# Streaming encoder trunk: loads spread over two queues, an own buffer for convolved values, a new order of the first loads, and the last store in parts

### Which function is being tuned?

```python
def conv_pool_mixer(h, w_in, dw_w, dw_b, ln_g, ln_b, pool_w, pool_scale, w_out):
    z = h @ w_in
    a = z[..., :512] * sigmoid(z[..., 512:1024]);  u = z[..., 1024:]
    a = causal_depthwise_conv(a, dw_w, width=31) + dw_b
    a = silu(layernorm(a, ln_g, ln_b))
    d = trailing_mean(u, windows=(2, 4, 8, 16), one per group of 128) - u
    p = per_group_matmul(d, pool_w) * pool_scale
    return concat(a, p) @ w_out

h = x
h = h + conv_pool_mixer(rmsnorm(h), ...)       # layer 0
h = h + (silu(n @ w1) * (n @ w3)) @ w2         # n = rmsnorm(h)
h = h + hgrn2_mixer(rmsnorm(h), ...)           # layer 1: 8 heads, 128x128 state
h = h + (silu(n @ w1) * (n @ w3)) @ w2
y = rmsnorm(h)
```

### Which lines change?

Matrix loads and the store of the half block that ends behind the start of the next block move from SyncE's to ScalarE's queue. The convolved values of the second half go to the buffer `tmp`. The first transfers are ordered anew, with own semaphores. The last store is cut into four parts. Some sums of squares and transposes take another place in TensorE's order.

```diff
+            cv_of = lambda s: tmp if s else cv
...
# TensorE: out_proj, ffn sums
                             if l == 0 and s == 0 and mo >= 4:
                                 pool_map(m, mo - 4, 1, 6 + mo % 2)
-                            if mo >= 2:
+                            if l == 0 and s == 0:
+                                for c in range(2 * mo - 10, 2 * mo - 8) if mo >= 5 else ():
+                                    norm_sum((m, "ffn", l, s), c, 4)
+                            elif mo >= 2:
                                 norm_sum((m, "ffn", l, s), mo - 2, 4 + s)
...
# TensorE: recurrence of a state block
+                            transposes(m, u - 2)
                             heads(i, m, u, 0, 1)
-                            transposes(m, u - 2)
...
# ScalarE: inputs
+                        if after_full(m) and p == 0:
+                            w.wait_ge(cw_out, 7)
+                            w.wait_ge(n_hn, m, "mix", 0, 1, 7)
+                            conv_weights_in(m, 4)
+                        if after_state(m) and p == 3:
+                            w.wait_ge(cw_out, 7)
+                            conv_weights_in(m, 6)
+                    if after_full(m):
+                        w.wait_ge(n_hn, m - 1, "fin", 0, 1, 7)
+                        t0 = t0_of[m - 1] - t0_of[first_full] + N[m - 1]
+                        act.dma_start(out=yT[:, :, t0:t0 + N[m - 1]], in_=hT[:, :, cols(m - 1, 1)]).then_inc(y_out[1].h, y_out[1].mark(m - 1, by=16))
...
+                def conv_weights_in(m, first):
+                    for e in range(first, 8):
+                        act.dma_start(out=cw_part(e), in_=cw_d[e]).then_inc(cw_in_act[e // 2].h, cw_in_act[e // 2].mark(m, by=16))
...
# VectorE: inputs, convolved
                     if m == 0:
-                        for e in range(4):
+                        for e in range(2):
                             conv_weights(m, e)
                         norm0(m, 0)
...
-                        if p >= 2 and m == 0:
+                        if m == 0:
                             conv_weights(m, p + 2)
...
                     w.wait_ge(cv_mm, m, g, s)
-                    if s:
-                        w.wait_ge(ca_a, m, 0, g)
...
# VectorE: start
                 w.wait_ge(c_act, "lnoml")
-                w.wait_ge(c_pool, "mask")
+                w.wait_ge(c_taps, "taps")
+                dve.tensor_copy(taps_sb, taps_f).then_inc(c_dve.h, c_dve.mark("taps"))
...
# GpSimd
-                pool.dma_start(out=taps_sb, in_=taps_d).then_inc(c_taps.h, c_taps.mark("taps", by=16))
...
                 for m in range(NP):
                     for j in range(4):
+                        if (m, j) == (0, 1):
+                            w.wait_ge(x_h[0], 0)
                         load(r8, w8, w8_in, w_in0[4 + j], (g_mm, m, "gate", j, 1), m, "gate", j)
                         load(r8, w8, w8_in, w_in0[j], (g_mm, m, "val", j, 1), m, "val", j)
...
# SyncE
-                load_x(0, 0, hT, x_h)
-                sp.dma_start(out=par, in_=par_d).then_inc(c_in.h, c_in.mark("par0", by=16))
-                sp.dma_start(out=inv.rearrange("p a b -> p (a b)"), in_=inv_d).then_inc(c_in.h, c_in.mark("par", by=16))
+                sp.dma_start(out=par, in_=par_d).then_inc(c_in.h, c_in.mark("par", by=16))
+                sp.dma_start(out=hT[:, 0:4, cols(0, 0)], in_=xT[:, 0:4, 0:N[0]]).then_inc(x_first.h, x_first.mark("x", by=16))
+                sp.dma_start(out=hT[:, 4:8, cols(0, 0)], in_=xT[:, 4:8, 0:N[0]]).then_inc(x_h[0].h, x_h[0].mark(0, by=16))
+                sp.dma_start(out=taps_f, in_=taps_d).then_inc(c_taps.h, c_taps.mark("taps", by=16))
+                sp.dma_start(out=inv.rearrange("p a b -> p (a b)"), in_=inv_d).then_inc(c_inv.h, c_inv.mark("inv", by=16))
                 load_x(0, 1, hT, x_h)
                 for m in range(NP):
-                    if after_state(m):
-                        conv_weights_in(m, range(6, 8), h_tr, m - 1, 7)
-                    if after_full(m):
-                        w.wait_ge(n_hn, m, "mix", 0, 1, 7)
-                        conv_weights_in(m, range(cw_built(m), 8), g_mm, m, "gate", 0, 0)
-                    if after_full(m):
-                        store_y(m - 1, 1)
                     by_phases(m, 0)
-                    if after_full(m):
-                        w.wait_ge(y_out[1], m - 1)
-                        load_x(m, 1, hT, x_h)
                     if m == 0:
                         for e in range(8):
                             w.wait_ge(d_mk, m, e)
                             sp.dma_start(out=cw_d[e], in_=cw_part(e)).then_inc(cw_out.h, cw_out.mark(e, by=16))
                     by_phases(m, 1)
+                    if after_full(m):
+                        w.wait_ge(y_out[1], m - 1)
+                        load_x(m, 1, hT, x_h)
...
-                store_y(NP - 1, 1)
+                t0 = t0_of[NP - 1] - t0_of[first_full] + N[NP - 1]
+                for c in range(0, 8, 2):
+                    w.wait_ge(n_hn, NP - 1, "fin", 0, 1, c + 1)
+                    sp.dma_start(out=yT[:, c:c + 2, t0:t0 + N[NP - 1]], in_=hT[:, c:c + 2, cols(NP - 1, 1)]).then_inc(y_out[1].h, y_out[1].mark(NP - 1, by=16))
```

More of the change, by code:

```diff
@@ L186, in build @@
             ("tA", [HL + 512], F32), ("tB", [HL + 512], F32))
+        ct_at = region + 2 * size([2, 16 * (HQ + 128)], BF16) + size([4, HL + T], F32) + size([3, 2304], BF16)
+        (taps_f,) = overlay(ct_at, ("taps_f", [16 * 36], F32))
         (cs,) = overlay(region, ("cs", [2, 16 * 128], BF16))
@@ L189, in build @@
         d_bf = hn[:, 0:4, :]
-        ct_at = region + 2 * size([2, 16 * (HQ + 128)], BF16) + size([4, HL + T], F32) + size([3, 2304], BF16)
         h1, xb = overlay(region, ("h1", [NJ, T], BF16), ("xb", [8, T], F32))
@@ L262, in passes @@
             c_taps = sem("consts_taps")
+            c_inv = sem("consts_inv")
             c_pool = sem("consts_pool")
@@ L266, in passes @@
             x_h = [sem("x_h%d" % s) for s in range(2)]
+            x_first = sem("x_first")
             x_b = [sem("x_b%d" % s) for s in range(2)]
@@ L283, in passes @@
             cw_out = sem("cw_out")
-            cw_in = [sem("cw_in%d" % g) for g in range(4)]
+            cw_in = [sem("cw_in%d" % g) for g in range(3)]
+            cw_in_act = [None, None, sem("cw_in_act2"), sem("cw_in_act3")]
             a4_in = [sem("a4_in%d" % s) for s in range(2)]
@@ L455, in convolved @@
                         if j % 2 == 0:
-                            w.wait_ge(*((d_mk, m, 2 * g + j // 2) if 2 * g < cw_built(m) else (cw_in[g], m)))
+                            w.wait_ge(*((d_mk, m, 2 * g + j // 2) if 2 * g < cw_built(m) else (cw_in_act[g] if g == 3 or after_full(m) else cw_in[g], m)))
                         for d in range(9):
@@ L729, in squares0 @@
                         for c in range(8):
-                            square((m, "mix", 0, s), hT, c, x_h[s], m)
+                            square((m, "mix", 0, s), hT, c, *((x_first, "x") if (m, s) == (0, 0) and c < 4 else (x_h[s], m)))
                 def inputs(m):
@@ L776, in inputs @@
                     ln_rstd(m, 1)
+                def conv_weights_in(m, first):
+                    for e in range(first, 8):
+                        act.dma_start(out=cw_part(e), in_=cw_d[e]).then_inc(cw_in_act[e // 2].h, cw_in_act[e // 2].mark(m, by=16))
                 def convolved(m, g, s):
-                    src = cv[:, g, 0:N[m]]
+                    src = cv_of(s)[:, g, 0:N[m]]
                     w.wait_ge(cv_ev, m, g, s)
@@ L798, in swish @@
                         i = 4 * g + j
-                        ins = act.activation(dst[:, g, j, :], cv[:, g, j * tq:(j + 1) * tq], AF.Silu, bias=LNB[:, i:i + 1], scale=LNG[:, i:i + 1])
+                        ins = act.activation(dst[:, g, j, :], cv_of(s)[:, g, j * tq:(j + 1) * tq], AF.Silu, bias=LNB[:, i:i + 1], scale=LNG[:, i:i + 1])
                     ins.then_inc(ca_a.h, ca_a.mark(m, s, g))
@@ L1084, in conv_weights @@
                 def conv_weights(m, e):
-                    w.wait_ge(c_taps, "taps")
-                    w.wait_ge(c_dve, "mask32")
+                    w.wait_ge(c_dve, "taps")
                     dve.tensor_tensor(cw_part(e).rearrange("p (a c) -> p a c", c=32), mask32.unsqueeze(1).to_broadcast([128, 72, 32]),
@@ L1109, in pool_group @@
                     if m == 0 and s == 0:
+                        w.wait_ge(c_inv, "inv")
                         dve.tensor_tensor(t16, src[:, HL:HL + 16], inv[:, g, :], ALU.mult).then_inc(po.h, po.mark(m, g, s, "t16"))
@@ L1117, in convolved @@
                     w.wait_ge(cv_mm, m, g, s)
-                    if s:
-                        w.wait_ge(ca_a, m, 0, g)
                     four = lambda ap: ap.rearrange("p (j t) -> p j t", j=4)
```

(12 more changed lines are left out.)

### Where does the old version spend its time?

How to read it: one execution, slowest core, us unless ns; L and a number is a source line. 1 busy time by engine, 2 the same in 40 slices (tenths; PEclk the granted TensorE clock), 3 DMA queues, 4 the chain that set the end, 5 groups by cost and what they waited for, 6 DMA issues and landing times.

```text
span 2293.6 us, 41500 instructions; the slowest of 8 cores (2270.9 to 2293.6 us)
## 1 busy us (share of the span) xinstructions
PE 2056.5 (90%) x15304; PEld 1314.1 (57%) x15304; DVE 887.7 (39%) x1591; ACT 882.9 (38%) x1520; POOL 316.0 (14%) x604
## 2 busy tenths in 40 slices
PE   2989999898999998889999879989899858988896
PEld 0444444655444446545555656767667647877785
DVE  3662111545512126462213553216632444236422
ACT  2362111655411128371113753119722344249421
POOL 1101101100120011102111102112121102122120
PEclk9999999999999999999999989999999989999998
DMA  6536605723473275437427347656394766676584
GB/s 136 151 63 99 100 7 100 191 43 83 64 127 54 39 161 108 86 62 125 73 50 198 54 86 129 109 106 97 58 191 76 153 148 113 129 139 104 89 156 88
DMA packets 123596, 237.61 MB, mean 104 GB/s; under 512 B 16256, under 2 KB 38912, under 8 KB 123392
## 3 DMA queue, kind: packets, MB, share of 16 engines
q0 software_dynamic: 85920, 181.20, 47.7%
q1 hardware_dynamic: 37472, 53.66, 7.1%
HBM read 397.80 MB, written 9.44 MB: 178 GB/s over the span
## 4 chain that ended last, share of the span: by engine, by line
PE 67%; ACT 10%; DVE 9%; issue 6%; DMA 5%; SPq 3%; DVEq 0%; ACTq 0%; POOLq 0%
PE ps L381 62%; DMA w<-ffn_w 3%; DVE hn L1009 2%; SPq L1453 2%; PE ps L368 1%; DVE hT L1022 1%; ACT cs L799 1%; PE ps L458 1%; SPq L1461 1%; DMA inv_sb<-invcnt 1%; DMA a<-a_st 1%; ACT L714 1%; DVE tA L1105 1%; DVE hT L1009 1%; ACT L859 1%
## 5 line engine op out<-in xcount | busy, mean ns | idle before, releaser
L381 PE MATMUL ps<-hn,w 128*128 128x256 bf16 (+3 forms) x6464 | 1066.0, 325 | 42.4 <-DVE hn L1009 21.7
L381 PEld LDWEIGHTS ps<-hn,w 128*128 128x128 bf16 x6464 | 634.4, 99 | 456.9 <-issue 84.6
L381 PE MATMUL ps<-h,w 128*128 128x512 bf16 (+3 forms) x2464 | 400.8, 322 | 16.5 <-DMA w<-ffn_w 16.0
L1163 DVE TENSOR_TENSOR h<-ps,tmp 128x512 bf16<-128x512 f32 (+3 forms) x308 | 169.0, 549 | 577.2 <-PE ps L381 558.8
L827 ACT ACTIVATE tmp<-ps 128x512 f32<-128x512 f32 (+3 forms) x308 | 148.7, 484 | 591.0 <-PE ps L381 588.0
L1365 POOL DMA_DIRECT2D w<-ffn_w x364 | 192.4, 529 | 1328.9 <-PE ps L381 1311.3
L381 PEld LDWEIGHTS ps<-h,w 128*128 128x128 bf16 x2464 | 240.1, 98 | 169.4 <-issue 19.8
L706 ACT ACTIVATE sqr<-hT 128x512 bf16<-128x512 f32 (+3 forms) x288 | 145.1, 529 | 466.3 <-DVE hT L1022 460.1
L1022 DVE TENSOR_TENSOR hT<-hT,ps 128x512 f32<-128x512 f32 (+3 forms) x224 | 120.9, 544 | 395.4 <-PE ps L381 395.2
L368 PE MATMUL ps<-sqr,onesb 128*128 128x512 bf16 (+3 forms) x288 | 85.4, 348 | 68.8 <-ACT sqr L706 67.8
L1009 DVE SCALAR_TENSOR_TENSOR hn<-hT,par_sb,rstd 128x512 bf16<-128x512 f32 (+3 forms) x208 | 118.4, 629 | 46.5 <-ACT rstd L716 46.5
(11 more groups left out here) (149 smaller groups left out, 1526.6 us busy)
## 6 DMA issues: line engine op xcount, KB each, us to landing
w<-ffn_w POOLq DMA_DIRECT2D x308, 256.0 KB, 5.8
w<-ffn_w POOLq DMA_DIRECT2D x56, 704.0 KB, 8.5
w<-hg_w_in POOLq DMA_DIRECT2D x112, 256.0 KB, 9.6
w<-cp_w_in POOLq DMA_DIRECT2D x60, 256.0 KB, 9.1
w<-cp_w_out POOLq DMA_DIRECT2D x40, 256.0 KB, 7.6
cwa<-conv_w SPq DMA_DIRECT2D x17, 576.0 KB, 9.9
hT<-xT SPq DMA_DIRECT2D x4, 2048.0 KB, 17.7
cwb<-conv_w SPq DMA_DIRECT2D x11, 576.0 KB, 17.2
```

The costliest lines, as they stand in the source:

```text
L381: ins = pe.matmul(out, lhs(k), rhs(k), start=first and i == 0, stop=last and i == len(ks) - 1)
L1163: dve.tensor_tensor(h1[:, j, cols(m, s)], ps[:, banks.of["up_b", m, l, j, s], 0:n], tmp[:, i % 4, 0:n], ALU.mult).then_inc(f_h1.h, f_h1.ma ...
```

### What were the times without the change?

| | |
|---|---|
| time, median of 3 runs | 2292.96 us (2289.16 to 2307.51) |
| profiled execution | 2295.12 us, span of the slowest core (core 1) 2293.6 us |
| spans of cores 0 to 7 | 2274.1, 2293.6, 2270.9, 2285.2, 2272.2, 2290.6, 2271.5, 2286.2 us |
| granted TensorE clock, cores 0 to 7 | 0.977, 0.963, 0.981, 0.964, 0.981, 0.967, 0.981, 0.967 |
| TensorE busy, core 1 | 2056.5 us (90%) |
| VectorE, ScalarE, GpSimd busy | 887.7, 882.9, 316.0 us |
| chain that ended last | PE 67%, ACT 10%, DVE 9%, issue 6%, DMA 5%, SPq 3% |

### What was predicted before the run?

The odd cores set the end, and the change acts where their TensorE waits. Gains 14 + 7 + 5 + 2 = 28 us, less 2 for contention, took 2293 to 2267 us, range 2252 to 2281.

### Did it help?

The kernel now needs 1.6% less time.

The changed kernel takes 0.9835 of the time before (95% interval 0.9815 to 0.9854): medians of 2257.45 us against 2299.04 us over five runs each. Runs in which the cores of one die showed a lower granted clock and took longer are left out of the ratio and of the means over cores further down. In the profiled executions the slowest core went from 2293.6 to 2252.9 us. All four odd cores shortened, by 35.5 to 47.0 us, and core 0 by 23.1 us (2274.1 to 2251.0), so that all eight cores now end within 6.3 us of each other.

A forecast was written before the change was run, and what follows sets the result against it.

The forecast's parts named there:

- The opening, 14 us predicted: Kernel start: parameters first, x almost alone on the DMA engines, two builds before the norm; first projection at 30 us, 14 us net.
- Elsewhere TensorE is almost continuously busy and nothing moves: Outside the opening, the mixer stage after a full block and the last store, the change was to gain nothing.
- The last block, 7 us predicted: Last block: a_st moves no longer queue behind weight loads and a store; issue 16.3 to about 9.5 us, 7 us saved.
- "0" for the blocks after state blocks: Three blocks after state blocks, 11.9 of 25.7 us of a_st waits: they keep their own issue limit, gain 0.
- 2 us off for weight loads: 2 us deducted from the gain for weight loads on ScalarE's queue that now run beside the a_st moves.
- its case for no gain: Weight loads delay a_st moves 4 us in four blocks, opening stays transfer-bound: about 2293 us; chance within 1% 0.36, slower 0.04.
- Sums of squares and own buffer, 5 us predicted: Norm sums delayed by two per step and second convolution's own buffer: about 1 us in each of five blocks, 5 us.
- The last store, 2 us predicted: Kernel end: the store takes 5.2 us after the final norm; cut in parts, 2 us less.

### Why was the prediction right in its direction and range, and wrong in its account?

**Main causes.** Three parts of the change won the time: the first weights are held back until x has landed, TensorE transposes the keys of the state blocks earlier, and matrix loads and a store no longer stand ahead of the convolution's small input moves in SyncE's queue. The mean end of the cores over the runs of each kernel, in us:

| kernel | runs | even cores | odd cores |
|---|---|---|---|
| before | 9 | 2273.5 | 2286.6 |
| changed | 4 | 2252.4 | 2247.6 |
| changed, old opening | 4 | 2258.4 (+6.0) | 2261.7 (+14.1) |
| changed, TensorE's old order in the state blocks | 4 | 2251.7 (-0.7) | 2263.7 (+16.1) |
| changed, loads and store back on SyncE's queue | 2 | 2257.9 (+5.5) | 2257.6 (+10.0) |
| before, with TensorE's new order alone | 9 | 2271.8 | 2275.8 |

In brackets is the distance to the changed kernel. That one was measured apart from the others; beside it the kernel before ended at 2272.2 us on the even cores and 2288.9 on the odd ones, in one run.

On the odd cores, which set the time before, the three add up to 40.2 us, and the change won 39.0 there. On the even cores they add up to 11 of 21.1 us; the runs don't show where the rest belongs. In the trace of the odd core 5, 37.7 us were won: 12.1 in the opening, 12.6 in the recurrences of the three state blocks, and 13.0 elsewhere, where its four waits for the convolution's transposed input fell by 10.6. The kernel as a whole took 2266.88 us with the old opening, 2269.16 with the old order, and 2261.2 and 2268.05 with the old queues, against 2257.45 for the whole change.

**The opening, 14 us predicted, 12.1 measured (core 5): right, by a partly wrong mechanism.** The forecast named three things: the parameters come first, the weights stay out of x's way, two builds instead of four stand ahead of the norm. The second is the one that the gain hangs on. With GpSimd's weights not held back, and the rest of the new opening kept, the kernel took 2268.37 us in one run and the first convolution started at 94.8 us on core 5, as before the change (94.2). The parameters' place did help the first projection of core 0, which then started at 22.1 us instead of 33.4 before, but the second half of x came late and that was lost again: the convolution started at 81.6 us, against 79.0 before. What the parameters' place is worth beside held-back weights wasn't run. With four builds instead of two the kernel took 2257.32 us in one run, and the convolution started 1.1 us later on core 5 and up to 4.6 us later on other odd cores, so the builds are a small term. The forecast had the first projection at 30 us; it starts at 33.7 on core 5. Before the change, x, twelve weights and the small tables were in flight together, at 197 to 253 GB/s from 15 to 45 us on core 5, and the squares of the block's second half waited for x until 49.5 us:

```profile
49.48 4.27 ACT L706 ACTIVATE sqr<-hT 128x512 bf16<-128x512 f32 x8 [4.88 <-DMA hT<-xT]
```

With ten weights held back they begin at 38.3 us. It counts which bytes come first, also across queues: with the one wait on GpSimd's queue removed, the squares of the second half, which wait for x on SyncE's queue, began at 39.1 instead of 26.6 us on core 0. The Trainium skill says that each DMA engine takes turns between the queues that have work for it (DMA: Bandwidth & Descriptors, Queues, rings and completion order), and this trace agrees.

**"Elsewhere TensorE is almost continuously busy and nothing moves": the step that failed.** The diff swaps the transposes of the keys with the projection of the values in the state blocks, and the forecast gave it nothing. It was worth 12.6 us on core 5. Before, TensorE transposed and then stood waiting for ScalarE's copy of those very keys. The timeline of core 5 before:

```profile
449.01 1.06 PE L596 MATMUL ps<-identb,km 128*128 128x128 bf16 x16
...
453.72 0.61 PE L608 MATMUL ps<-its,kTs 128*128 128x128 bf16 x8 [3.66 <-ACT kTs L852]
455.66 1.01 PE L608 MATMUL ps<-its,kTs 128*128 128x128 bf16 x8 [1.33 <-ACT its L885]
```

and after:

```profile
429.74 1.06 PE L604 MATMUL ps<-identb,km 128*128 128x128 bf16 x16
430.63 3.74 PE L386 MATMUL ps<-w,hn 128*128 128x128 bf16 x64
436.66 3.73 PE L386 MATMUL ps<-w,hn 128*128 128x128 bf16 x64 [2.29 <-ACT SNs L883]
...
441.98 0.61 PE L616 MATMUL ps<-its,kTs 128*128 128x128 bf16 x8 [1.58 <-ACT kTs L876]
```

The projection now lies between the transposes and their use. The waits at these places fall by 9.8 us, from 21.0 to 11.2, of which 6.6 are the new wait for ScalarE to empty the projection's banks. Over the three recurrences TensorE is idle 6.2 us less (23.1 to 16.9) and busy 6.4 us less (187.4 to 181.0) with the same matmuls, and the second goes with the clock: the granted clock of the three was 0.95, 0.92 and 0.92 before and 0.97, 1.00 and 0.95 after. With the old order put back into the changed kernel it was 0.92 in all three, with 188.3 us busy; with the new order alone in the kernel before it was 0.97, 0.97 and 0.95, with 183.7. In the stretch around the second recurrence's waits it was 0.85 before and 1.00 after, with 1.2 and 2.4 GHz as the two levels:

```profile
870.00:911.00 41.00, 33.56 (x361) 23.53 (x358) 21.76 (x30) 34.75 (x48) 3.69 (x7) 0.85 0.36 54
```

```profile
849.00:890.00 41.00, 34.72 (x391) 24.77 (x390) 27.04 (x36) 39.36 (x53) 4.23 (x8) 1.00 0.49 81
```

The columns are the stretch and its length, busy time and count of TensorE, its weight loads, VectorE, ScalarE and GpSimd, then granted clock, DMA share and GB/s. With the order alone changed in the kernel before, the three recurrences of core 5 took 200.1 us instead of 210.5 and the kernel 0.9949 of the time; with it alone undone, 211.3. The rows for this stood in the list of TensorE's waits of core 5 before, below those that the forecast used, 13.7 us for the copied keys and 7.3 for the copied values (total, times, longest):

```profile
PE ps L608 <- ACT kTs L852: 13.7, 6, 3.8
PE ps L608 <- ACT its L885: 7.3, 6, 1.3
```

**The last block, 7 us predicted: the wait shrank by 4.7.** TensorE's wait for its transposed input went from 12.90 to 8.18 us on core 5. The first move's issue and the last one's landing, in the chain on core 5 before and after:

```profile
1835.11 4.99 SPq L1453
...
1850.87 4.46 DMA a<-a_st
1855.33 0.24 issue
```

```profile
1803.24 0.59 SPq L1478
...
1813.68 5.22 DMA a<-a_st
1818.91 0.24 issue
```

The mechanism was right: sixteen small moves stood behind four weight loads and a store, and their issue shrank from 16.3 to 10.4 us. The size was off: the forecast had 9.5 us for the issue, and the last move now lands 5.2 us after it was issued, where it was 4.5. With the loads back the wait is 12.84 us. On core 0, which has two such blocks, the two waits were 12.8 and 12.4 us before and are 6.9 and 7.6 now, and 9.1 and 13.0 with the loads back.

**"0" for the blocks after state blocks: wrong.** The waits there, 12.2 us on core 5, shrank too: from 1.7, 3.2 and 7.2 us to none shown, 0.8 and 5.5. The forecast took them to be limited by their own sixteen issues alone. With the loads back on SyncE's queue they are 1.3, 2.9 and 7.6 us, so what was won there was the queue as well. The forecast also took 2 us off for weight loads that now run beside the moves, and its case for no gain had them delay the moves by 4 us in each of four blocks. The last block shows no such delay: the median landing of its moves was 4.5 us before and is 4.1 now. (That case's own sum, 16 us lost against 14 won on 2293, gives 2295, and its 8.1 MB are 7.8 by the trace.)

**Sums of squares and own buffer, 5 us predicted: nothing of it is seen.** Behind the opening (from 100 us on) TensorE's wait for squares fell on core 5 from 31.6 to 21.1 us and on core 0 from 21.6 to 15.8, but its waits before the pool map's matmuls (the maps of the trailing means) rose from 0.9 to 14.8 and from 0.8 to 10.0. On core 5 in block 1, 3.4 us for squares became 0.7, and where the pool map had waited 0.9 us it now waits 3.3:

```profile
PE ps L487 <- DVE hn L1131: 1.9, 1, 1.9
...
PE ps L487 <- ACT cat L830: 1.4, 1, 1.4
```

From a block's first convolution to its recurrence, where both parts act, core 0 takes 320.0, 320.0 and 284.0 us before and 320.4, 320.8 and 285.2 after. Neither part was tried alone, so what each is worth by itself stays open.

**The last store, 2 us predicted: right.** From the end of the final norm to the end of the kernel, core 0 takes 10.5 us before and 8.3 after, core 5 5.1 and 2.6. It was not run alone.

**The sum** of 26 us fell short of what core 5 shows, 37.7, by about the 12.6 us left out for the transposes. That the other errors nearly cancel is luck: the opening was 1.9 us too high, the last block 2.3 and the sums and buffer 5, while the blocks after state blocks gave 5.9 us instead of 0 and the 2 us taken off for contention didn't come. The kernel fell by about 38 us (2293 times 0.0165), still inside the range. The forecast spoke of the odd cores only. They are no longer the slow ones: the even cores, without state blocks, now end 4.8 us later in the mean, and one of them is the slowest in three of four runs. So the time doesn't show all that was won on the odd cores: with TensorE's old order they end 16.1 us later, and the kernel takes 11.7 us more.

### What carries over to other kernels?

When an engine produces something that a second engine must copy before the first can use it, put independent work between the two. Look for that wait even where the engine seems 90% busy: here it was 21 us in the list of waits. At the start of a kernel, what counts is which bytes land first, so hold back the loads that aren't needed yet; a new order of the small ones alone gave nothing by the first convolution. Where cores run different programs, forecast each kind by itself: the gain ends where the other kind becomes the slowest.

### What did the runs show that I had not expected?

A small transfer can be held up for microseconds at its issue by what stands ahead in its queue: the first a_st move of the last block took 4.99 us to issue on core 5 before, 0.59 us with the loads on ScalarE's queue, and 2.26 us with the loads put back (7.09 us on core 0). The Trainium skill says that issuing from several engines saves only the time of issuing, "which is usually small relative to the DMA itself" (DMA: Bandwidth & Descriptors, Issuing engines are not separate DMA queues). The trace agrees that issue time is what was saved: the median landing of a move hardly changed, 4.5 and 4.1 us. But here that issue time was on the path, 5.9 us of it.

The odd cores begin several us later than the even ones. The first transfer was issued at 5.94 us and took 4.20 us on core 5, and at 2.62 us and 0.40 us on core 0, after the change; before it was 5.81 and 4.62 against 2.75 and 0.71. The cause wasn't sought, and the change left it as it was.
